# Delta steps of a hybrid-decoder kernel: normed output formed last and transposed in the next step; kd and kbg as broadcast DVE products

**Profiler page.** One profiled execution on the slowest core, in us unless ns is written; L12 is line 12 of the kernel. 1 busy time (PEld: TensorE's weight loads), 2 busy tenths in 40 slices (PEclk: granted clock), 3 DMA queues, 4 the chain that ended last, 5 costly groups with the idle time before them and its releaser, 6 DMA issues.

```text
span 1899.3 us, 29583 instructions; the slowest of 8 cores (1878.0 to 1899.3 us)
## 1 busy us (share of the span) xinstructions
PE 1599.2 (84%) x9408; PEld 911.7 (48%) x9408; DVE 1037.5 (55%) x1793; ACT 852.5 (45%) x1933; POOL 347.9 (18%) x294
## 2 busy tenths in 40 slices
PE   1677755887888875998888889999989999999998
PEld 1433323555555552455555555555555455454553
DVE  2466763565566562555555532333337766565568
ACT  3478833554555541666665642333334032031136
POOL 0011103333233332012212212221120100000000
PEclk9988975787688885988888989999999999999999
DMA  9300003000200005211221392211195321322214
GB/s 197 87 0 1 1 3 58 12 23 18 40 23 24 23 23 97 55 45 45 66 69 45 75 186 74 73 56 42 49 190 169 50 34 30 45 40 39 40 22 179
DMA packets 94452, 111.40 MB, mean 59 GB/s; under 512 B 6338, under 2 KB 77762, under 8 KB 94202
## 3 DMA queue, kind: packets, MB, share of 16 engines
q0 software_dynamic: 44768, 37.28, 14.0%
q1 hardware_dynamic: 47528, 71.57, 12.3%
q10 hardware_dynamic: 2008, 0.69, 0.2%
HBM read 115.75 MB, written 31.04 MB: 77 GB/s over the span
## 4 chain that ended last, share of the span: by engine, by line
PE 49%; DVE 4%; ACT 3%; issue 2%; DMA 2%; DVEq 0%; POOL 0%; ACTq 0%; POOLq 0%; SPq 0%
PE pb L117 48%; DVE onb L134 1%; PE pb L120 1%; ACT fE L123 1%; DMA wsl<-w_ffn_in 1%; DMA wv<-w_in 1%; DVE gtmp L126 1%; DVE gat L126 1%; ACT L123 1%; DVE Sb L134 0%; DVE cvf L134 0%; DVE kt L126 0%; ACT eE L123 0%; ACT jk L123 0%; DVE obT L126 0%
## 5 line engine op out<-in xcount | busy, mean ns | idle before, releaser
L117 PE MATMUL pb<-hT,wsl 128*128 128x416 bf16 x2240 | 411.8, 347 | 16.9 <-ACT pre L123 13.4
L117 PEld LDWEIGHTS pb<-hT,wsl 128*128 128x128 bf16 x2240 | 222.3, 100 | 207.4 <-issue 42.4
L123 ACT ACTIVATE preF<-pb 128x416 f32<-128x416 f32 x110 | 56.4, 522 | 277.0 <-PE pb L117 277.0
L117 PE MATMUL pb<-wsl,aT 128*128 128x512 bf16 (+1 forms) x748 | 163.1, 379 | 0.6 <-DVE aT L126 0.6
L126 DVE TENSOR_TENSOR x<-x,pb 128x512 f32<-128x512 f32 (+1 forms) x136 | 93.3, 686 | 55.8 <-PE pb L117 54.4
L117 PEld LDWEIGHTS pb<-wsl,aT 128*128 128x128 bf16 (+1 forms) x748 | 72.2, 98 | 90.6 <-issue 5.1
L126 DVE TENSOR_TENSOR aT<-gu,pb 128x416 bf16<-128x416 bf16 x110 | 61.9, 586 | 89.1 <-PE pb L117 57.8
L134 DVE SCALAR_TENSOR_TENSOR cvf<-preF,pw,cvf 128x2064 f32<-128x2064 f32 x44 | 104.2, 2369 | 4.6
L1444 POOL TENSOR_TENSOR Sgn<-Sgn,gtmp 128x1024 f32<-128x1024 f32 x16 | 37.9, 2367 | 282.9 <-DVE gtmp L126 282.9
L134 DVE SCALAR_TENSOR_TENSOR cv<-pre,wcaT,cv 128x2064 f32<-128x2064 f32 x36 | 85.3, 2369 | 3.8
L117 PE MATMUL pb<-hT,wfl 128*128 128x416 bf16 x320 | 82.7, 415 | 0.0
(11 more groups left out here) (298 smaller groups left out, 3157.4 us busy)
## 6 DMA issues: line engine op xcount, KB each, us to landing
wsl<-w_ffn_in POOLq DMA_DIRECT2D x22, 512.0 KB, 7.8
x1d<-xr SPq DMA_DIRECT2D x20, 416.0 KB
xst<-xp SPq DMA_DIRECT2D x16, 512.0 KB, 15.7
Sg<-sg SPq DMA_DIRECT2D x16, 512.0 KB, 4.3
ng_s<-Sgn SPq DMA_DIRECT2D x16, 512.0 KB, 3.0
x<-x1d SPq DMA_DIRECT2D x16, 512.0 KB, 15.8
y_p<-preF SPq DMA_DIRECT2D x15, 512.0 KB, 2.7
xr<-xp SPq DMA_DIRECT2D x18, 416.0 KB
```

Source lines behind the costliest of these rows:

```text
L117: return pe.matmul(out, lhsT=lhsT, rhs=rhs, start=first, stop=last)
L123: return act.activation(out=out, in_=in_, func=func, **kw)
```

**Old kernel.**

| what | value |
|---|---|
| time, median of 3 (lowest to highest) | 1900.89 us (1899.83 to 1902.75) |
| profiled execution, its time | 1900.94 us |
| its span on the slowest core (core 7) | 1899.3 us |
| spans of the eight cores | 1878.0 to 1899.3 us |
| mean granted TensorE clock of the two dies | 0.901, 0.902 |
| PE, DVE, ACT, POOL busy over the span | 84%, 55%, 45%, 18% |
| first and last kbg instruction of the delta stage | 314.6 us, 699.5 us |

**Reference program.**

```python
def _delta_chunk_step(S, inp):
    q, k, v, g, beta = inp
    G = jnp.cumsum(g, axis=-1)
    decay = jnp.exp(jnp.where(causal, G[..., :, None] - G[..., None, :], -jnp.inf))
    kb = k * beta[..., None]
    M = jnp.where(strict, jnp.einsum('bhid,bhjd->bhij', kb, k) * decay, 0.0)
    T = lax.linalg.triangular_solve(eye + M, eye, left_side=True, lower=True)
    u = jnp.einsum('bhij,bhje->bhie', T, v * beta[..., None])
    w = jnp.einsum('bhij,bhjd->bhid', T, kb * jnp.exp(G)[..., None])
    v_new = u - jnp.einsum('bhcd,bhde->bhce', w, S)
    attn = jnp.einsum('bhid,bhjd->bhij', q, k) * decay
    o = (jnp.einsum('bhcd,bhde->bhce', q * jnp.exp(G)[..., None], S)
         + jnp.einsum('bhij,bhje->bhie', attn, v_new))
    S = (S * jnp.exp(gl)[..., None, None]
         + jnp.einsum('bhcd,bhce->bhde', k * jnp.exp(gl[..., None] - G)[..., None], v_new))
    return S, o
...
    o_a = rmsnorm(o_a, onorm_a) * jax.nn.silu(za.astype(f32).reshape(bsz, t, HA, DVA))
```

**Change tried.** The four `kbg` products move from ACT to DVE. There `kd` and `kbg` are each one TENSOR_TENSOR over all heads with a broadcast column per head, in place of four TENSOR_SCALARs for `kd` and four ACTIVATEs for `kbg`; ACT forms only `vb`, and waits for both. The product of the normed output `on` becomes DVE's last work of a step; its transpose on PE and the copy to `oaT` on ACT come in the next step, ahead of its first fill unit.

```diff
--- before.py
+++ after.py
@@ -579,7 +579,7 @@
         s_act, s_dve, s_pe, d_gall = sem("s_act"), sem("s_dve"), sem("s_pe"), sem("d_gall")
         g_zero, g_tri, p_G, d_tm, g_msk, a_El, a_eG, g_qg = (sem(x) for x in "g_zero g_tri p_G d_tm g_msk a_El a_eG g_qg".split())
         p_kk, d_A0, p_tA, a_B0, g_P0, p_XZ, a_A, d_B, a_B, p_Y, d_P = (sem(x) for x in "p_kk d_A0 p_tA a_B0 g_P0 p_XZ a_A d_B a_B p_Y d_P".split())
-        p_kq, d_atm, p_kv, a_kbg, d_kd, p_uw, a_u, d_wT = (sem(x) for x in "p_kq d_atm p_kv a_kbg d_kd p_uw a_u d_wT".split())
+        p_kq, d_atm, p_kv, a_vb, d_kbg, d_kd, p_uw, a_u, d_wT = (sem(x) for x in "p_kq d_atm p_kv a_vb d_kbg d_kd p_uw a_u d_wT".split())
         p_wS, d_vn, p_kvo, p_o, d_S, a_Sbf, a_ss, a_ol, a_or, d_on, p_ot, a_oT = (sem(x) for x in "p_wS d_vn p_kvo p_o d_S a_Sbf a_ss a_ol a_or d_on p_ot a_oT".split())
         ld_S = [sem("ld_S%d" % i) for i in range(2)]
         st_S = [sem("st_S%d" % i) for i in range(2)]
@@ -792,8 +792,8 @@
         def pe_kk(t):
             c0, n = TILES[t]
             if t:
-                pe.wait_ge(a_kbg, t)
-                pe.wait_ge(d_kd, t)
+                pe.wait_ge(a_vb, t)
+                pe.wait_ge(d_kbg, t)
             for h in range(4):
                 i = mm(heads(1)[0:n, h, 0:n], kvT[:, h, c0:c0 + n], kvT[:, h, c0:c0 + n])
             i.then_inc(p_kk, 1)
@@ -863,7 +863,8 @@
         def pe_uw(t):
             n = TILES[t][1]
             p = P_of(nsq(t))
-            pe.wait_ge(a_kbg, t + 1)
+            pe.wait_ge(a_vb, t + 1)
+            pe.wait_ge(d_kbg, t + 1)
             pe.wait_ge(d_P, sq0(t + 1))
             for h in range(4):
                 mm(heads(4)[0:n, h, :], p[0:n, h, 0:n], vb[0:n, h, :])
@@ -962,6 +963,8 @@
                 if inv:
                     pe_square(Q, 0)
                     pe_kq(Q)
+                if R >= 1:
+                    pe_oT(R - 1)
                 pe_fill(step, 0)
                 if first:
                     pe_G(F)
@@ -993,14 +996,13 @@
                     pe_inverse(Q, 3)
                     pe_square(Q, 4)
                 pe_fill(step, 2)
-                if rec:
-                    pe_oT(R)
                 if inv and nsq(Q) > 3:
                     pe_inverse(Q, 4)
                 if dec:
                     pe_dec_bc(b)
                 if inv:
                     pe_uw(Q)
+            pe_oT(16)
             pe.wait_ge(d_df, 3)
             pe.wait_ge(d_dt, 16)
             mm(PB[0][:, 0:64], ones_f[:, :], fin[:, 0:64]).then_inc(p_df, 1)
@@ -1038,14 +1040,12 @@
 
         def act_vk(t):
             n = TILES[t][1]
-            act.wait_ge(d_kd, t + 1)
+            act.wait_ge(d_kbg, t + 1)
             if t:
                 act.wait_ge(p_uw, t)
             for h in range(4):
-                af(vb[0:n, h, :], bf4(1)[0:n, 4 + h, :], AF.Copy, scale=sca[0:n, t, h:h + 1])
-            for h in range(4):
-                i = af(kbg[0:n, h, :], bf4(1)[0:n, h, :], AF.Copy, scale=sca[0:n, t, 28 + h:29 + h])
-            i.then_inc(a_kbg, 1)
+                i = af(vb[0:n, h, :], bf4(1)[0:n, 4 + h, :], AF.Copy, scale=sca[0:n, t, h:h + 1])
+            i.then_inc(a_vb, 1)
 
         def act_u(t):
             n = TILES[t][1]
@@ -1108,6 +1108,8 @@
                 two = rec and len(chunks(R)) == 2
                 if inv:
                     act_A(Q, 0)
+                if R >= 1:
+                    act_oT(R - 1)
                 act_fill(step, 0)
                 if first:
                     act_eG(F)
@@ -1133,10 +1135,9 @@
                 if inv and nsq(Q) > 3:
                     act_A(Q, 4)
                 act_fill(step, 2)
-                if rec:
-                    act_oT(R)
                 if inv:
                     act_u(Q)
+            act_oT(16)
             act.wait_ge(p_df, 2)
             af(fin[:, 64:128], PB[0][:, 64:128], AF.Ln, scale=1.0 / 128, bias=eps_col[:, 0:1]).then_inc(a_df, 1)
             act.wait_ge(a_df, 1)
@@ -1175,9 +1176,10 @@
             dve.wait_ge(p_kv, t + 1)
             if t > 1:
                 dve.wait_ge(p_kvo, ch0(t - 1))
-            for h in range(4):
-                i = ts(kd[t % 2][0:n, h, :], bf4(1)[0:n, h, :], sca[0:n, t, 24 + h:25 + h], ALU.mult)
-            i.then_inc(d_kd, 1)
+            tt(kd[t % 2][0:n, :, :], bf4(1)[0:n, 0:4, :], bc(sca[0:n, t, 24:28], 128), ALU.mult).then_inc(d_kd, 1)
+            if t:
+                dve.wait_ge(p_uw, t)
+            tt(kbg[0:n, :, :], bf4(1)[0:n, 0:4, :], bc(sca[0:n, t, 28:32], 128), ALU.mult).then_inc(d_kbg, 1)
 
         def dve_atm(t):
             n = TILES[t][1]
@@ -1273,14 +1275,14 @@
                     dve_dec_err(b)
                 if inv and nsq(Q) > 3:
                     dve_P(Q, 3)
-                if rec:
-                    dve_on(R)
                 if inv and nsq(Q) > 3:
                     dve_P(Q, 4)
                 if dec:
                     dve_dec_dt(b)
                 if inv:
                     dve_wT(Q)
+                if rec:
+                    dve_on(R)
 
             hb4 = lambda t: t.rearrange("p (h b) -> p h b", h=4)
             tt(hb4(fin[:, 0:64]), decq[:, 0:4, :], decq[:, 4:8, :], ALU.mult).then_inc(d_df, 1)
```

**Forecast.** The prediction took a delta step as bound by a chain hopping between engines in fixed order, with no engine full. Gains of 9 and 10 us less 3 us gave 16 us, so 1885 us, range 1874 to 1896 us.

**After the run.** Run time went down by 1.3%.

The changed kernel takes 1874.3 us against 1900.4 us before. The ratio is 0.9868 with a 95% interval of 0.9820 to 0.9916: faster by about 25 us, with 16 to 34 us inside the interval. The profiled execution has a span of 1872.7 us on its slowest core, core 6 (before 1899.3 us, core 7).

A forecast was written before the change was run, and what follows sets the result against it.

The forecast's parts named there:

- The middle of the step: Around kd and kbg: broadcast products on DVE, only vb on ACT, 0.55 us earlier, 9 us over 17 tiles.
- The end of the step: PE's 0.95 us wait for on goes; capped gain 0.6 us a step, 10 us over 16 steps.
- this cap: End of a step: decode broadcast still needs ddiag, ending 0.43 us before on; gain held to 0.6 us a step.
- the last update of the inverse, P: End of a step, on DVE: P no longer stands behind the 1.12 us of on; no separate gain given.
- The give-back: On DVE, on ahead of the next vn costs about 0.15 us a step; 3 us in all with the middle.
- The later `vn` and P in the middle: On DVE mid-step, kbg holds up vn and P by 0.5 us, mostly in slack; counted within the 3 us.
- The way to the other side: DVE ends last in both places, some 0.5 us a step, time 1909 us; chance of slower 0.09.

**Why the prediction was right in direction and short by ten microseconds.**

The main cause of the gain: every one of the delta steps (24.4 us long) had two places where the chain of hand-overs between engines stood still for work that need not be there, and the change shortens both. With kd and kbg formed on DVE alone (the kd and kbg part) a step took 23.5 us, with the normed output's transpose and copy put into the next step alone and `on` formed last (the normed-output part) 23.6 us, with both 22.8 us. The forecast was 1885 us, a gain of 16 us; measured were 1874.3 us and 25 to 26 us. That is at the very end of the range, 1874 to 1896 us: both waits were found, but 0.4 us less and the time would have been outside, so that the range held is in part luck.

**The middle of the step: right.** The forecast was that two broadcast products on DVE and `vb` alone on ACT, in place of a narrow kd on DVE and eight products on ACT, bring the next tile's k-k product and first matrix A0 0.55 us forward. The terms that it names, 0.85 + 1.15 + 1.15 against 0.66 + 0.66 + 1.15 us, are 0.68 us apart; its rounded 3.2 and 2.65 us add 0.05 to the first and 0.18 to the second without a reason. In the steps shown, the k-k product began 3.43 us after kd before and 2.81 us after, 0.62 us less. From the start of kd to the end of A0 it became 6.29 to 5.68 us, 0.61 us a step, 10.4 us over 17 tiles; with this part alone it is the same 5.68 us. The broadcast product was estimated at 0.66 us from the one in the trace (664 ns) and took 0.68 us. About half of the gain is the width: with eight narrow products on DVE instead of two wide ones the stretch took 6.02 us. The first row is from the groups of the delta stage of the kernel after, the second from those of the narrow variant (busy us, mean ns):

```profile
L126 DVE TENSOR_TENSOR kbg<-pb,sca 128x512 bf16<-128x512 bf16 (+1 forms) x17 | 11.6, 680 | 0.0
```

```profile
L130 DVE TENSOR_SCALAR kbg<-pb,sca 128x128 bf16<-128x128 bf16 (+1 forms) x68 | 14.4, 273 | 0.0
```

Four narrow products are 14.4 / 17 = 0.85 us, one wide one 0.68 us. The Trainium skill, VectorE: DVE Perf Modes, section "Why PSUM operands drop a tier", says that an operand in PSUM takes the faster modes away, and the table ahead of it puts tensor_tensor at one element a cycle there; the trace agrees, since the bf16 product from PSUM takes 680 ns and the f32 one before took 664 ns (the column operand is f32 in both). The same 512 columns cost 0.17 us more as four instructions than as one.

**The end of the step: mechanism right, size too small.** The forecast was that PE's wait for `on` (0.95 us a step) goes but that only 0.6 us is won, because the decode broadcast needs `ddiag`, which ends 0.43 us before `on`. From the end of A0 to the u and w matmuls a step won 0.70 us with this part alone and 0.92 us with both. The term that was mis-sized is this cap, read from one kind of step only. Steps come in two kinds, as the kernel before shows a step later (timeline):

```profile
587.61 1.83 PE L117 MATMUL pb<-hT,wfl 128*128 128x416 bf16 x5
...
589.00 1.04 POOL L734 TENSOR_TENSOR ddiag<-c_ident,derr 128x512 f32<-128x512 f32 x1 [10.94 <-DVE derr L126]
...
589.34 1.12 DVE L134 SCALAR_TENSOR_TENSOR on<-pb,sc,onA_bc 128x128 bf16<-128x128 f32 x4
...
590.61 0.58 PE L120 MATMUL pb<-ident_b,on 128*128 128x128 bf16 x4 [1.17 <-DVE on L134]
590.99 0.63 PE L117 MATMUL pb<-P,A 128*128 128x128 bf16 x4
...
591.41 2.02 PE L117 MATMUL pb<-ddiag,ones_f 128*128 128x512 f32 x2
```

In this kind PE waits 1.17 us, and then runs the decode broadcast at half clock in 2.02 us; in the other kind the fill unit ahead is the slow one, PE waits only 0.2 us, and the broadcast takes 1.08 us. The step of the forecast was of the other kind. Of 104 steps (13 on each of eight cores) 54 waited over 0.8 us for `on`, 1.8 us in the mean, with a granted clock of 0.51 from the broadcast to the u and w matmuls; the other 50 waited 0.25 us, at 0.99. The forecast also left out that the transpose itself, 0.38 us of PE at half clock (from its start at 590.61 to the next start at 590.99 us), leaves this stretch.

The cap is real but lies further out. Before, the broadcast began 1.22 us after the end of `ddiag` in the mean; after the change 0.37 us, in no step less than 0.14 us, and in 46 of 104 steps less than 0.2 us. So in those steps `ddiag` ends last or nearly so, and in the others, as in the step shown of the kernel after (`ddiag` ended at 573.36, the broadcast began at 573.95 us), the broadcast stands behind the fill unit and the last inverse matmul.

The forecast also named the last update of the inverse, P, standing behind the 1.12 us of `on` as part of the gain. That was wrong: with `on` back ahead of P on DVE and only the transpose a step later, a step took the same 23.57 us. What held the step was PE's wait for `on` ahead of its transpose.

**The give-back: about the right size, in the wrong place.** It was put at 0.15 us a step, because `on` would delay the next `vn` on DVE, and at 3 us in all. `vn` was not delayed: it started 1.76 us after `wT` in the mean before, 1.73 us with the normed-output part alone and 1.74 us with both. What was given back is the transpose on PE, now ahead of the first fill unit: in steps at full clock `kd` began 8.04 us after `wT` with the normed-output part alone instead of 7.82 us, 0.22 us a step. In the mean this does not show (8.39 us before, 8.32 us with that part, 8.41 us with both), because fewer steps start at half clock. The later `vn` and P in the middle, behind `kbg` on DVE, were slack as forecast: with the kd and kbg part alone the stretch behind A0 took 8.63 us against 8.69. The forecast left out the end of the stage: from the last `wT` to the decode part of `oaT` it took 23.8 us after and 22.1 us before. There `on` stands on DVE ahead of the last products of the decode output: with only the normed-output part it took 23.2 us, and 21.7 us with `on` formed in its old place.

**The term that was missing: TensorE's clock.** The forecast had no term for it. The fastest steps took 22.97, 22.36, 22.30 and 21.74 us for before, kd and kbg part, normed-output part, both. That is 1.23 us a step for both, or 21 us over 17 steps, less the tail. The average step won 1.59 us. The other 0.36 us is that the mean step stood 1.42 us above the fastest before and 1.06 us after. The fastest steps are not all at full clock (the fastest before was granted 0.85, the fastest after 0.92), so the split is checked another way: time at half clock fell from 8.9 to 6.8 us a step, and a line through the 104 steps of each kernel (step length against time at half clock) gives about 0.18 us more for each us at half clock, and 22.84 us before and 21.54 us after for a step without any. By this estimate about 1.3 us a step are the engines' order and about 0.3 us the clock. The first two steps, which the mean leaves out, fell from 47.6 to 42.4 us together, 2.6 us a step, while their granted clock rose from 0.75 and 0.76 to 0.87 and 0.93.

The windows from the first to the last full steps, before and after, on the slowest core (window, then busy us (instructions) of PE, PEld, DVE, ACT, POOL, then granted clock):

```profile
324.00:690.00 366.00, 302.20 (x2282) 195.63 (x2282) 214.36 (x533) 193.80 (x588) 129.83 (x116) 0.81 0.09 23
```

```profile
325.00:667.00 342.00, 285.53 (x2278) 184.47 (x2278) 218.80 (x499) 176.76 (x527) 130.06 (x116) 0.84 0.10 24
```

In the middle of the stage, PE is granted 0.81 before and 0.84 after, a mix of 1.2 and 2.4 GHz. What half clock costs can be read at the start of a step, before the change: at full clock the stretch up to `kd` has a granted clock of 1.00, in a step that started slow 0.77, and there the products took 0.31 instead of 0.22 us each and eight fill matmuls 2.34 instead of 1.57 us.

```profile
617.40:626.80 9.40, 8.19 (x79) 5.59 (x80) 7.04 (x17) 4.09 (x11) 6.87 (x6) 1.00 0.21 58
641.40:650.70 9.30, 8.29 (x62) 5.39 (x62) 5.51 (x11) 3.49 (x8) 6.56 (x6) 0.77 0.21 56
```

On average 3.0 of a core's 13 steps reached `kd` later than 9 us before, 1.6 with the kd and kbg part, 2.0 with the normed-output part, 1.5 with both. The Trainium skill, TensorE: Matmul & The Clock Gate, section "A second HAM failure mode: psum-queue depth-cycling", says that frequent short idle times of PE between groups of matmuls let its clock swing between the two levels. The traces agree in direction: short waits were taken away and the share at half clock fell, to a granted clock of 0.87, 0.85 and 0.85 over the 13 steps of all cores with the kd and kbg part, the normed-output part and both, from 0.82. No run separated the clock from the waits, so that the shorter waits are what raised the clock is argued, not shown.

**The way to the other side** was that DVE would end last in both places and the kernel take 1909 us. DVE's busy time in the delta stretch rose only from 214.4 to 218.8 us while the stretch shrank by 24 us, and PE waited for `on` 0.2 us in all in nine steps.

**What to carry to other kernels.**

Where a step is one chain that hops between engines, cost a move by what the waiting engine gets earlier: here eight ACT products in front of PE's next matmul were cut to four for 0.27 us a step, and two wide DVE products in place of eight narrow ones gave 0.34 us more. When a product is consumed only by a transpose and a copy, look whether the in-order engine in front of it can do something else and take it a step later; then where the product is formed may not matter, as here in the steps, but it did behind the last one, where 1.5 us hung on it. Read at least two consecutive steps before a cap is drawn from one, and compare steps of like granted clock as well as the mean ones, so that the engine order and TensorE's clock come apart.

**What the runs showed of the hardware.**

TensorE dropped to half clock in a stretch in which its idle times were short: in the step shown of the kernel before, the longest of PE's waits between 570 and 590 us were 1.22, 1.11 and 1.48 us, and yet the clock fell during the fill unit that began at 587.08 us. Between 593 and 594 us the matmuls of 128 columns took 0.31 us each, where they had taken 0.22 us at 583 us. Two of the waits, and the window with its granted clock (0.65):

```profile
571.00 0.38 PE L117 MATMUL pb<-Sbf,wT 128*64 128x128 bf16 x4 [1.22 <-DVE wT L1195]
...
586.63 0.38 PE L117 MATMUL pb<-P,A 128*128 128x128 bf16 x4 [1.48 <-ACT A L123]
```

```profile
585.00:594.00 9.00, 6.36 (x37) 3.48 (x34) 4.40 (x12) 4.91 (x18) 2.15 (x2) 0.65 0.01 4
```

The granted clock took part in the result of every run: the kd and kbg part touches nothing ahead of `kd`, and still the stretch from `wT` to `kd` became 0.23 us shorter a step (8.39 to 8.16 us).

A chain of ACT products has a price by the piece: four of 128 columns took 1.14 to 1.17 us, 395 ns each with overlap. The Trainium skill, ScalarE: Activation LUTs, section "What ACT_TABLE_LOAD costs", gives a fixed part and a part per column for an ACTIVATE with an operand per partition, which makes an estimate of 0.39 us for 128 columns; the trace agrees with its 395 ns.
